# Stick-breaking attention: running sums and the first 16 tokens multiplied as high and low parts

## The diff under test

The running sums and the softplus of the 16 first keys also get a high and a low part. ScalarE makes the high part of each running sum (144, 272 and 400 columns) after the copies of the same part of the head, waiting for GpSimd's sum; VectorE writes the low part over the sum. `subtract_sums` then multiplies the float32r triangle and a float32r square of minus ones by high and low instead of one float32 product. TensorE no longer waits for `sb_run` itself, since the low parts imply it. The high parts of two sums lie in the unused ends of the rows of `x_hi` and `x_lo`, so they are read as 8 rows of 18 or 34 columns.

```diff
@@ -1354,14 +1357,24 @@
         log_t = take("log", LPK)
         sp_lo = sb("sb_softplus_lo", 3, LPK, dt=F32R, at=PAD_AT)
         sp_hi0 = sb("sb_softplus_hi0", LBLK[0][2], dt=F32R, at=SQB_AT)
-        sp_hi1 = sb("sb_softplus_hi1", LOFF[4] - LOFF[1], dt=F32R, at=CST_AT + 4 * 4 * P)
+        sp_hi1 = sb("sb_softplus_hi1", LPK - LOFF[1], dt=F32R, at=CST_AT + 4 * 4 * P)
         tri_r = sb("sb_tri", P, dt=F32R, at=SQA_AT + 4 * LBLK[1][2])
         SP_SPLIT = ((sp_hi1[:, LOFF[2] - LOFF[1]:LOFF[4] - LOFF[1]], LOFF[2], LOFF[4], 0),
+                    (sp_hi1[:, LOFF[4] - LOFF[1]:LPK - LOFF[1]], LOFF[4], LPK, 0),
                     (sp_hi1[:, 0:LOFF[2] - LOFF[1]], LOFF[1], LOFF[2], 1),
                     (sp_hi0[:, 416:LOFF[1]], 416, LOFF[1], 1),
                     (sp_hi0[:, 0:416], 0, 416, 2))
         run_t = {1: sb("sb_run1", LBLK[1][2], at=SQA_AT), 2: sb("sb_run2", LBLK[2][2], at=RVAR_AT),
                  3: sb("sb_run3", LBLK[3][2], at=RVAR_AT + 4 * LBLK[2][2])}
+        run_lo = {1: sb("sb_run_lo1", LBLK[1][2], dt=F32R, at=SQA_AT), 2: sb("sb_run_lo2", LBLK[2][2], dt=F32R, at=RVAR_AT),
+                  3: sb("sb_run_lo3", LBLK[3][2], dt=F32R, at=RVAR_AT + 4 * LBLK[2][2])}
+        run_hi = {1: take("run_hi1", LBLK[1][2], dt=F32R)[:], 2: row_ends["x_hi"][:, :, 0:LBLK[2][2] // KT],
+                  3: row_ends["x_lo"][:, :, 0:LBLK[3][2] // KT]}
+        ones_r = take("ones", P, dt=F32R)
+        sp_lo4 = take("softplus_lo4", META, dt=F32R)
+
+        def as_rows(i, v):
+            return v if i == 1 else v.rearrange("p (a n) -> p a n", a=KT)
         q_swap = sb("sb_q_swap", LA - P, at=CST_AT + 4 * 12 * P)
         o_hi = sb("o_hi", KT, LA, dt=F32R, at=X0)
         o_lo = sb("o_lo", KT, LA, dt=F32R, at=X0 + KT * LA * 4)
@@ -1472,24 +1485,25 @@
                 b0 = sb_base(hh)
                 for k, (_, pieces, _, _) in enumerate(SB_PARTS):
                     pe.wait_ge(S("sb_masked"), 3 * hh + k + 1)
-                    pe.wait_ge(S("sb_run"), 3 * hh + (2 if k == 0 else 3))
                     pe.wait_ge(S("sb_sp_lo"), 3 * hh + k + 1)
                     for i, bk, c, t, m in pieces:
                         p = packed(i, t)
-                        if i == 4:
-                            mm = pe.matmul(ps[:, b0 + bk, c:c + m], neg_tri, sp_t[:, hh % 3, p:p + m],
+                        high = sp_hi1[:, p - LOFF[1]:p - LOFF[1] + m] if i else sp_hi0[:, p:p + m]
+                        for v in (high, sp_lo[:, hh % 3, p:p + m] if i < 4 else sp_lo4[:]):
+                            mm = pe.matmul(ps[:, b0 + bk, c:c + m], tri_r[:], v,
                                            start=False, stop=True, skip_group_check=True)
-                        else:
-                            high = sp_hi1[:, p - LOFF[1]:p - LOFF[1] + m] if i else sp_hi0[:, p:p + m]
-                            for v in (high, sp_lo[:, hh % 3, p:p + m]):
-                                mm = pe.matmul(ps[:, b0 + bk, c:c + m], tri_r[:], v,
-                                               start=False, stop=True, skip_group_check=True)
                         if i < 4:
                             sj = LBLK[i + 1][0]
                             a = max(t, sj)
-                            later = run_t[i + 1][:, a - sj:t + m - sj] if i < 3 else sp_t[:, hh % 3, packed(4, a):LPK]
-                            mm = pe.matmul(ps[:, b0 + bk, c + a - t:c + m], neg_ones, later,
-                                           start=False, stop=True, skip_group_check=True)
+                            acc = ps[:, b0 + bk, c + a - t:c + m]
+                            if i == 3:
+                                later = (sp_hi1[:, LOFF[4] - LOFF[1]:LPK - LOFF[1]], sp_lo4[:])
+                            elif i == 0:
+                                later = (run_hi[1][:, a - sj:t + m - sj], run_lo[1][:, a - sj:t + m - sj])
+                            else:
+                                later, acc = (run_hi[i + 1], as_rows(i + 1, run_lo[i + 1][:])), as_rows(i + 1, acc)
+                            for v in later:
+                                mm = pe.matmul(acc, ones_r[:], v, start=False, stop=True, skip_group_check=True)
                     mm.then_inc(S("sb_sums"), 1)
 
             def values(p):
@@ -1630,6 +1644,9 @@
                     for high, o, e, part in SP_SPLIT:
                         if part == k:
                             op = act.activation(high, sp_t[:, hh % 3, o:e], ACT.Copy)
+                    for i in ((3,), (2, 1), ())[k]:
+                        act.wait_ge(S("sb_run"), 3 * hh + 4 - i)
+                        op = act.activation(run_hi[i], as_rows(i, run_t[i][:]), ACT.Copy)
                     op.then_inc(S("sb_sp_hi"), 1)
 
             def out_hi(p):
@@ -1638,6 +1655,7 @@
                     op = act.activation(o_hi[:, p, l0:l0 + m], ps[:, o_bank(p) + bk, c:c + m], ACT.Copy)
                 op.then_inc(S("sb_o_hi"), 1)
 
+            act.activation(ones_r[:], neg_ones, ACT.Copy)
             act.activation(tri_r[:], neg_tri, ACT.Copy).then_inc(S("sb_tri"), 1)
             act.wait_ge(S("sb_zero"), 1)
             softplus_parts(0)
@@ -1713,7 +1731,11 @@
                         dve.wait_ge(S("sb_run"), 3 * hh + 2 + k)
                     for high, o, e, part in SP_SPLIT:
                         if part == k:
-                            op = dve.tensor_tensor(sp_lo[:, hh % 3, o:e], sp_t[:, hh % 3, o:e], high.bitcast(F32), ALU.subtract)
+                            low = sp_lo[:, hh % 3, o:e] if o < LOFF[4] else sp_lo4[:]
+                            op = dve.tensor_tensor(low, sp_t[:, hh % 3, o:e], high.bitcast(F32), ALU.subtract)
+                    for i in ((3,), (2, 1), ())[k]:
+                        op = dve.tensor_tensor(as_rows(i, run_lo[i][:]), as_rows(i, run_t[i][:]), run_hi[i].bitcast(F32),
+                                               ALU.subtract)
                     op.then_inc(S("sb_sp_lo"), 1)
 
             def out_lo(p):
```

More of the change, by code:

```diff
@@ L141, in build_program @@
         h = sb("h", KT, LA)
+        row_ends = {}
         def padded(name, n, dt=F32, at=None):
             t, at = place(name, [P, n, ROW], dt, at)
+            row_ends[name] = t[:, :, LA:ROW]
             return t[:, :, 0:LA], at
```

## The computation

```python
def _stick_breaking_attention(q, k, v):
    ...
    for i in range(lp // SB_Q_BLOCK):
        t0, t1 = i * SB_Q_BLOCK, (i + 1) * SB_Q_BLOCK
        logits = jnp.einsum('bthd,bshd->bhts', q[:, t0:t1], k[:, :t1]).astype(jnp.float32) * scale
        ...
        visible = s_idx < t_idx
        log_keep = jnp.where(visible, jax.nn.log_sigmoid(-logits), 0.0)
        later = lax.cumsum(log_keep, axis=3, reverse=True) - log_keep
        log_w = jnp.where(visible, jax.nn.log_sigmoid(logits) + later, -jnp.inf)
        w = jnp.exp(log_w).astype(v.dtype)
        outs.append(jnp.einsum('bhts,bshd->bthd', w, v[:, :t1]))
```

## Baseline

| | before |
|---|---|
| time, median of 3 | 2923.1 us |
| profiled execution, its own time | 2923.74 us |
| its span | 2922.0 us |
| TensorE (PE) busy | 2844.6 us, 97% |
| VectorE (DVE) busy | 1841.6 us, 63% |
| ScalarE (ACT) busy | 1125.6 us, 39% |
| GpSimd (POOL) busy | 488.5 us, 17% |
| the head loop's 965 to 990 us: PE, DVE, ACT, POOL busy | 24.31, 16.48, 17.29, 11.20 us of 25.00 |

### Its profile

One profiled execution on the slowest core, in us unless ns is written; L12 is line 12 of the kernel. 1 busy time (PEld: TensorE's weight loads), 2 busy tenths in 40 slices (PEclk: granted clock), 3 DMA queues, 4 the chain that ended last, 5 costly groups with the idle time before them and its releaser, 6 DMA issues.

```text
span 2922.0 us, 50391 instructions
## 1 busy us (share of the span) xinstructions
PE 2844.6 (97%) x19731; PEld 2511.7 (86%) x19731; DVE 1841.6 (63%) x2709; ACT 1125.6 (39%) x1937; POOL 488.5 (17%) x518
## 2 busy tenths in 40 slices
PE   8999899999999999999999999999999999999998
PEld 8997799999999889989987777888887777788886
DVE  7874777766655666857576665444578776654444
ACT  4245634322245665322243333222333564432223
POOL 4411214200012443400010001000034221100001
PEclk9999999999999999999999999999999999999999
DMA  4231022232232112322333322333333200133332
GB/s 137 91 94 51 23 65 88 87 94 91 90 103 85 55 50 66 95 93 92 94 108 104 101 85 87 94 100 95 95 99 94 69 6 2 51 95 94 101 94 86
DMA packets 71088, 241.20 MB, mean 83 GB/s; under 512 B 8336, under 2 KB 13456, under 8 KB 70928
## 3 DMA queue, kind: packets, MB, share of 16 engines
q1 hardware_dynamic: 69648, 234.75, 25.9%
q0 software_dynamic: 1280, 4.20, 0.5%
HBM read 231.51 MB, written 2.10 MB: 80 GB/s over the span
## 4 chain that ended last, share of the span: by engine, by line
PE 77%; DVE 13%; issue 5%; ACT 3%; POOL 2%; DVEq 1%; DMA 0%; SPq 0%; ACTq 0%; POOLq 0%
PE ps L280 44%; PE ps L309 21%; DVE conv_acc L356 4%; DVE conv_in L343 1%; DVE conv_acc L353 1%; DVE w_low L239 1%; PE ps L1491 1%; PE ps L1485 1%; POOL sb_run L1816 1%; PE ps L1934 1%; PE ps L1967 1%; PE ps L1512 1%; ACT x_hi L370 1%; PE ps L2347 1%; ACT w_high L234 1%
## 5 line engine op out<-in xcount | busy, mean ns | idle before, releaser
L280 PE MATMUL ps<-x_hi,w_high 128*128 128x264 f32 (+2 forms) x2712 | 698.2, 316 | 17.3 <-DVE x_lo L375 13.2
L280 PE MATMUL ps<-x_hi,w_low 128*128 128x264 f32 (+2 forms) x2712 | 693.1, 314 | 0.0
L280 PE MATMUL ps<-x_lo,w_high 128*128 128x264 f32 (+2 forms) x2712 | 692.6, 314 | 0.0
L234 ACT ACTIVATE w_high<-w_raw 128x1024 fp32r<-128x1024 f32 x426 | 446.6, 1050 | 406.1 <-DMA w_raw<-in_slabs 405.9
L239 DVE TENSOR_TENSOR w_low<-w_raw,w_high 128x1024 fp32r<-128x1024 f32 x346 | 434.5, 1256 | 183.6 <-ACT w_high L234 183.2
L280 PEld LDWEIGHTS ps<-x_hi,w_high 128*128 128x128 f32 x2712 | 445.2, 189 | 54.2 <-issue 11.5
L280 PEld LDWEIGHTS ps<-x_lo,w_high 128*128 128x128 f32 x2712 | 445.0, 189 | 30.8 <-issue 1.0
L280 PEld LDWEIGHTS ps<-x_hi,w_low 128*128 128x128 f32 x2712 | 445.1, 189 | 30.5
L356 DVE SCALAR_TENSOR_TENSOR conv_acc<-conv_in,par,conv_acc 128x528 f32<-128x528 f32 (+1 forms) x320 | 362.8, 1134 | 46.7 <-DVE conv_acc L353 3.7
L459 POOL TENSOR_TENSOR sqa<-sqa,rvar 128x512 f32<-128x512 f32 (+2 forms) x31 | 42.4, 1367 | 1342.8 <-ACT rvar L451 1341.5
L391 DVE TENSOR_TENSOR h<-ps,h 128x512 f32<-128x512 f32 (+1 forms) x120 | 83.3, 694 | 282.8 <-PE ps L280 192.7
(11 more groups left out here) (471 smaller groups left out, 4431.9 us busy)
## 6 DMA issues: line engine op xcount, KB each, us to landing
w_raw<-in_slabs SPq DMA_DIRECT2D x426, 512.0 KB, 3.6
rel_bias<-in_rel POOLq DMA_DIRECT2D x16, 256.0 KB, 2.8
h<-in_x SPq DMA_DIRECT2D x4, 528.0 KB, 7.5
out_y<-h SPq DMA_DIRECT2D x8, 256.0 KB, 2.1
sb_q_swap<-mix_x SPq DMA_DIRECT2D x16, 100.0 KB, 2.2
rel_k_swap<-mix_x SPq DMA_DIRECT2D x16, 96.0 KB, 2.9
mix_b<-mix_x SPq DMA_DIRECT2D x16, 64.0 KB, 2.3
rel_q_swap<-mix_x SPq DMA_DIRECT2D x16, 64.0 KB, 2.4
```

The lines of the kernel that those rows point to most:

```text
L234: act.activation(w_high[:, n % RING, :], w_raw[:, n % RING, :], ACT.Copy).then_inc(S("w_hi"), 1)
L280: mm = pe.matmul(ps[:, 2 * tslot + k, 0:n], w, a[:, kb, c:c + n], start=first, stop=fin)
```

## Timing with the edit

The edit cost 0.92% of the run time.

The changed kernel takes 2950.5 us (median of 4 runs, 2947.2 to 2953.4), against 2923.3 us before (2922.8 to 2925.2, with one run more than above): a ratio of 1.0092, 95% interval 1.0076 to 1.0108. It is 27 us slower. The profiled execution is the fastest of the four (2947.2 us).

What follows compares the result with a forecast made beforehand. At the v transposes a chain of other engines, not TensorE's work, was taken to set the time. Six pairs added 5 us and the last two some 2: 2923 + 7 = 2930 us; forecast 2929, range 2916 to 2938.

Steps and rivals of the forecast that it cites:

- the chain: GpSimd's last running sum, VectorE's low parts, then v, before TensorE goes on: about 1.55 us longer in each odd head.
- a pair grows by 0.8 us: Attention loop: each odd head's chain grows about 1.55 us, shorter sums return 0.7 us; six pairs add 5 us.
- the 7 us that the prediction added up: Attention stage: six pairs grow by 5 us, the last two pairs, with the same chain, by some 2 us.
- the shorter sums give back 0.7 us: TensorE's running-sum products: 0.7 us saved a head, recovered in odd heads; little in even ones, where VectorE's minima set time.
- The price: Running-sum products: 1.4 us for a head's 832 wide columns at full precision; two reduced-precision products each cost about half.
- The other side: ScalarE and VectorE fit extra work into waits for GpSimd; all 11 us of TensorE is won, 2912 us; chance of faster 0.2.

## Looking back

### Why the prediction was wrong

The forecast was 2929 us, range 2916 to 2938; the kernel takes 2950.5 us. The direction was right, the size was not.

**Right: the chain.** The prediction said that the rounding of the last running sum on ScalarE and the new subtractions on VectorE come ahead of the v that TensorE waits for, 1.55 us more in each odd head. The chain from GpSimd's last sum to v grew from 1.45 to 2.78 us, and TensorE's wait there from 0.7 to about 2.2 us a pair. With the added copies and subtractions alone, and the old products, the kernel took 2959.2 us; so the added work is the cause, and the products are not.

**The step that failed: "a pair grows by 0.8 us".** It let TensorE run on at the same speed after a longer wait, and so put the clock at nothing. In the trace the mean granted clock of a pair falls from 1.00 to 0.94 or 0.88, with stretches at 1.2 GHz soon after the wait, on the sums that VectorE waits for next. A pair grew by 2.2 or 3.8 us. With the wait filled by 20 products that nobody needs, the clock in the loop stayed at 1.00, a pair took 26.3 us in place of 28.5 on average, and the kernel 2939.5 us. So 2.2 us of a pair's 2.8 are the half clock. This is the main cause of the measured outcome: the longer wait, and above all the half clock that follows it, which makes 11 us in five pairs (2.2 us times five, an estimate) of the 23.5 us by which the profiled span grew. What is left of the stage's loss, 3 us in the five pairs, 2.1 us ahead of them and 1.7 us behind, is close to the 7 us that the prediction added up. The Trainium skill, page "TensorE: Matmul & The Clock Gate", section "HAM oscillation — how this bites in real kernels", describes a loop in which each iteration's wait sends TensorE to half clock, so that the next iteration begins slow. The trace agrees in part: the mean clock was 0.94 or 0.88 in each of five pairs, but the work right behind the wait still ran at full clock, the fall came 0.7 to 2.0 us later, and behind the sixth wait it did not come.

**A size that was off, and luck in the sum: "the shorter sums give back 0.7 us" in odd heads, and little in even ones.** TensorE's own work fell from 25.01 to 24.14 us a pair, 0.44 us a head and not 0.7. The price was right for the two widest products, which went from 0.46 and 0.50 us to 0.26 each with the new products alone, but it was scaled up from them: those of 144 and 112 columns went only from 0.24 and 0.27 us to 0.18 and 0.22, because a short product costs about 0.1 us however narrow, and two stand for each one of before. On the other hand both heads of a pair gave it back, not one. At full clock TensorE's wait grew by 1.5 us a pair and its work fell by 0.9, which leaves the 0.6 us of the kernel with the filled wait; the 0.8 us of the prediction came near it because the two errors work against each other.

**The other side.** The prediction named a way to 2912 us: the extra work fits into times of waiting for GpSimd, and all of TensorE's saving is won. It did not come about, and less extra work alone would not have been enough. With the new products and none of the parts of the sums a pair took 25.55 us against 25.70, TensorE waiting 1.4 us of it, since ScalarE, GpSimd and VectorE form a loop of that length. When GpSimd's sums were taken out as well, the same TensorE instructions ran in 24.06 us a pair and the kernel took 2912.3 us (in both kernels the products read stand-in data, so the attention's numbers were wrong).

**Left open.** Which wait brings the half clock: with the 400-column sum back as float32 it followed two of six waits of 1.1 to 1.2 us, with the whole change five of six that were longer, and with the products alone none of six of 1.4 us; so the length of the one wait does not decide it. The loop starts 2.1 us later, with about 3 us more of waiting ahead of it; that was not tried by itself. About 6 us of the profiled difference arise in later stages with the same instructions, where the half clock varies between profiles.

### What to carry to other kernels

When an engine is 97% busy, look for the place where it still waits: work taken from it there becomes waiting, and work added to the chain that ends there costs its length, and more if the clock falls after the wait. Price an added wait of TensorE with the granted clock of the stretch behind it, and see where in the other engines' queues the result stands: two places moved in VectorE's queue, and one running sum less, turned 2950 us into 2921 us with the same kind of products (the two places are the taking of v and, in the last two pairs, the first addition to the residual). Price short products one by one, not by columns.

### What the runs showed of the hardware that was not expected

A wait of 2.2 us or more before the transposes of a pair was followed by a stretch at 1.2 GHz in five of six pairs of the changed kernel. In the same place six waits of 0.7 to 0.9 us and six of 1.4 us were followed by full clock, but of six waits of 1.1 to 1.2 us two were followed by half clock (means of 0.93 and 0.91 over the 25 us around them). Eight float32r products in a row, six of 112 columns and two of 16, took 0.106 us each, so a 16-column product costs nearly as much as one of 112. One more: VectorE's rounding copy of the same 400 columns took 0.35 us in one half of a pair and 1.31 us in the other. The rows are of the kernel with the whole change in which GpSimd's masks come ahead of its sums and VectorE rounds the last sum itself; the cause was not tried:

```profile
986.00 1.31 DVE L1747 CAST sb_run_hi<-sb_run 128x400 fp32r<-128x400 f32 x1
...
998.78 0.35 DVE L1747 CAST sb_run_hi<-sb_run 128x400 fp32r<-128x400 f32 x1
```
